# The last tile's residual row, transposes and logits by halves, and the parts of the normalised row made from the residual row

### What does this kernel compute?

```python
x = x + g1 * rms_norm(ox, attn_post_norm[l])            # x1 in the kernel
hx = rms_norm(x, ffn_pre_norm[l]) * (1 + sc2) + sh2
g_logits = (h @ w_group + b_group)                      # 4
e_logits = (h @ w_router + b_router)                    # 32
g_idx = argmax(g_logits); top_p, top_i = top_k(softmax(e_logits of that group), 2)
gate = einsum('td,edf->tef', hs, w_gate); up = einsum('td,edf->tef', hs, w_up)
return einsum('tef,efd->td', silu(gate) * up * cs[..., None], w_down)
```

### What does the change do?

For the last tile x1 is written in two halves of 512 columns, TensorE transposes four blocks after each, VectorE copies both halves of h2T, and TensorE starts the logits on the first. Tile 2's low part moves from before the last x1 to after those copies. For all tiles the float32 normalised row xn2 is no longer stored: ScalarE writes the high part from x1 and the root, and VectorE makes the rest as x1 times the root less the high part (earlier than before). The last tile's rest and low part both run on VectorE inside the routing code; before, the low part was on GpSimd. GpSimd's memsets of yH and yL wait for the last transposes alone.

```diff
             def h2_transposes(ti):
+                if ti == NT - 1:
+                    pe.wait_ge(h2T_a, ti)
+                    pe.wait_ge(h2T_d, ti)
+                    for k in range(KD):
+                        if k % 4 == 0:
+                            pe.wait_ge(x1_ready if k else x1_half, NT if k else 1)
+                        last = tr(PS[:, k // 4, (k % 4) * P:(k % 4 + 1) * P], x1[:, ti, k * P:(k + 1) * P], ident)
+                        if k % 4 == 3:
+                            last.then_inc(h2t_half, 1)
+                    return
...
             def logits(ti):
...
-                pe.wait_ge(h2T_a, ti + 1)
-                pe.wait_ge(h2T_d, ti + 1)
+                if ti < NT - 1:
+                    pe.wait_ge(h2T_a, ti + 1)
+                    pe.wait_ge(h2T_d, ti + 1)
                 w = NG + NE
                 for k in range(KD):
+                    if ti == NT - 1 and k % 4 == 0:
+                        pe.wait_ge(h2T_hi if k else h2T_lo, 1)
...
                    accum_out=ss[:, S_FFN + ti:S_FFN + ti + 1]).then_inc(ffn_sq, 1)
-                if ti == NT - 1:
-                    h2T_out(ti)
                 act.wait_ge(ffn_rstd, ti + 1)
-                if ti >= 2:
-                    act.wait_ge(rest_ready, ti - 1)
-                fn(xn2[:, ti % 2, :], x1[:, ti, :], ACT.Copy, scale=rstd[:, S_FFN + ti:S_FFN + ti + 1]).then_inc(xn2_ready, 1)
-                act.wait_ge(xn2_ready, ti + 1)
-                fn(xparts[:, 0, ti, :], xn2[:, ti % 2, :], ACT.Copy).then_inc(high_cut, 1)
+                fn(xparts[:, 0, ti, :], x1[:, ti, :], ACT.Copy, scale=rstd[:, S_FFN + ti:S_FFN + ti + 1]).then_inc(high_cut, 1)
...
+            def rest_part(ti):
+
+                dve.wait_ge(ffn_rstd, ti + 1)
+                dve.wait_ge(high_cut, ti + 1)
+                if ti:
+                    dve.wait_ge(parts_ready, ti)
+                V_.scalar_tensor_tensor(out=rest_tmp[:, :], in0=x1[:, ti, :],
+                                        scalar=rstd[:, S_FFN + ti:S_FFN + ti + 1], in1=xparts[:, 0, ti, :],
+                                        op0=ALU.mult, op1=ALU.subtract).then_inc(rest_ready, 1)
...
-                if ti:
+                if 0 < ti < NT - 1:
                     low_part(ti - 1)
                 dve.wait_ge(mix_rstd, ti + 1)
                 dve.wait_ge(mixg_ready, ti + 1)
-                V_.scalar_tensor_tensor(out=x1[:, ti, :], in0=mixg[:, :],
-                                        scalar=rstd[:, S_MIX + ti:S_MIX + ti + 1], in1=x1[:, ti, :],
-                                        op0=ALU.mult, op1=ALU.add).then_inc(x1_ready, 1)
-                if ti == NT - 1:
+                halves = (slice(0, D),) if ti < NT - 1 else (slice(0, D // 2), slice(D // 2, D))
+                for c_ in halves:
+                    V_.scalar_tensor_tensor(out=x1[:, ti, c_], in0=mixg[:, c_],
+                                            scalar=rstd[:, S_MIX + ti:S_MIX + ti + 1], in1=x1[:, ti, c_],
+                                            op0=ALU.mult, op1=ALU.add
+                                            ).then_inc(x1_ready if c_ is halves[-1] else x1_half, 1)
+                if ti < NT - 1:
+                    rest_part(ti)
                     h2T_out(ti)
-                dve.wait_ge(high_cut, ti + 1)
-                if ti:
-                    dve.wait_ge(parts_ready, ti)
-                tt(rest_tmp[:, :], xn2[:, ti % 2, :], xparts[:, 0, ti, :], ALU.subtract).then_inc(rest_ready, 1)
-                if ti < NT - 1:
-                    h2T_out(ti)
-
+
+            for n, out_ in enumerate((h2T_lo, h2T_hi)):
+                dve.wait_ge(h2t_half, n + 1)
+                cp(h2T[:, 4 * n:4 * n + 4, (NT - 1) * P:], PS[:, n, :].rearrange("p (k t) -> p k t", k=4)).then_inc(out_, 1)
+            low_part(NT - 2)
             dve.wait_ge(lg_done, NT)
...
             first_max(oh1, m1, es[:, :, :], EPG)
+            rest_part(NT - 1)
             then(V_.scalar_tensor_tensor(out=e1t[:, :, :], in0=oh1[:, :, :], scalar=NEG, in1=es[:, :, :],
...
             then(V_.memset(slotval[:, :, NE:], -1.0))
+            low_part(NT - 1)
             dve.wait_ge(pos_done, 1)
...
             G.memset(MT[:, :].bitcast(F32), 0.0).then_inc(mt_ready, 1)
-            pool.wait_ge(mid_cut, NT)
-            G.tensor_tensor(xparts[:, 2, NT - 1, :], rest_tmp[:, :], xparts[:, 1, NT - 1, :],
-                            ALU.subtract).then_inc(parts_ready, 1)
-            pool.wait_ge(h2t_done, NT)
+            pool.wait_ge(h2t_half, 2)
```

More of the change, by code:

```diff
@@ L152, in backbone_layer @@
     x1 = at("x1", [P, NT, D], F32, 168 * KB)
-    xn2 = at("xn2", [P, 2, D], F32, 184 * KB)
     acc = at("acc", [P, NT, D], F32, 96 * KB)
@@ L261, in backbone_layer @@
          grp_sq, grp_rstd, oT_ready, ont_done, mix_sq, mix_rstd, ffn_sq, ffn_rstd,
-         xn2_ready, high_cut, mid_cut, rest_ready, parts_ready, h2t_done, h2T_a, h2T_d, lg_done, gdiff, gexp_ready,
+         high_cut, mid_cut, rest_ready, parts_ready, h2t_done, h2T_a, h2T_d, lg_done, gdiff, gexp_ready,
          d21_ready, e21_ready, mask_ready, pos_done, route_ready) = map(sem, (
@@ L265, in backbone_layer @@
             "ot_done", "onat_ready", "grp_sq", "grp_rstd", "oT_ready", "ont_done", "mix_sq",
-            "mix_rstd", "ffn_sq", "ffn_rstd", "xn2_ready", "high_cut", "mid_cut", "rest_ready",
+            "mix_rstd", "ffn_sq", "ffn_rstd", "high_cut", "mid_cut", "rest_ready",
             "parts_ready", "h2t_done", "h2T_a", "h2T_d", "lg_done", "gdiff", "gexp_ready", "d21_ready",
@@ L277, in backbone_layer @@
         row_zero = sem("row_zero")
+        x1_half, h2t_half, h2T_lo, h2T_hi = map(sem, ("x1_half", "h2t_half", "h2T_lo", "h2T_hi"))
         xc_ready, xta_out, ctxt_done, gain_in = map(sem, ("xc_ready", "xta_out", "ctxt_done", "gain_in"))
@@ L1151, in one_round @@
                 expert_pair(it0 + PAIRS - 1, more=False)
-            act.wait_ge(h2T_a, NT)
+            act.wait_ge(h2T_a, NT - 1)
+            act.wait_ge(h2T_hi, 1)
             one_round(0)
```

### What does the profiler show before the change?

The page is one execution under the profiler, slowest core; times in us unless marked ns, Lnnn a source line. Parts: engine busy times, 40 slices in busy tenths (PEclk is TensorE's granted clock), DMA queues, the critical chain, the costliest instruction groups (busy, mean ns, idle before and its releaser), DMA issues.

```text
span 936.1 us, 13843 instructions
## 1 busy us (share of the span) xinstructions
PE 878.7 (94%) x5283; PEld 469.3 (50%) x5283; DVE 405.2 (43%) x743; ACT 255.8 (27%) x529; POOL 46.8 (5%) x71
## 2 busy tenths in 40 slices
PE   3999999799999999859999999999999999999996
PEld 2445546555666545445455445544554455445533
DVE  2117444666777613463334433443344334433435
ACT  4034222566666435321110111011101110111002
POOL 2102011000000001130000000000000000000002
PEclk9999999999999999959999999999999999999999
DMA  9986423400000270168999999999999999999982
GB/s 329 384 310 208 151 70 111 179 2 1 1 1 1 91 270 1 47 223 299 355 396 389 396 397 393 390 397 397 391 392 397 397 389 395 397 395 388 397 322 91
DMA packets 104585, 246.68 MB, mean 264 GB/s; under 512 B 5844, under 2 KB 6044, under 8 KB 104552
## 3 DMA queue, kind: packets, MB, share of 16 engines
q1 hardware_dynamic: 103712, 244.36, 69.5%
q0 software_dynamic: 528, 1.28, 0.5%
q10 hardware_dynamic: 312, 0.60, 0.2%
HBM read 244.13 MB, written 2.10 MB: 263 GB/s over the span
## 4 chain that ended last, share of the span: by engine, by line
PE 90%; DVE 4%; ACT 3%; issue 2%; DMA 1%; POOL 0%; SPq 0%; ACTq 0%; DVEq 0%
PE PS L825 24%; PE PS L881 12%; PE PS L801 9%; PE PS L596 6%; PE PS L737 6%; PE PS L511 5%; PE PS L689 4%; PE PS L813 4%; PE PS L814 3%; PE PS L673 3%; PE PS L461 2%; PE PS L654 2%; ACT Pb L1062 2%; PE PS L675 1%; PE PS L655 1%
## 5 line engine op out<-in xcount | busy, mean ns | idle before, releaser
L825 PE MATMUL PS<-slot,xT 128*64 128x512 f32 x1024 | 226.2, 594 | 0.1
L825 PEld LDWEIGHTS PS<-slot,xT 128*64 128x64 f32 x1024 | 72.0, 137 | 142.2 <-issue 142.2
L1515 DVE TENSOR_TENSOR acc<-PS,acc 128x512 f32<-128x512 f32 x128 | 79.3, 682 | 99.6 <-PE PS L814 99.6
L881 PE MATMUL PS<-slot,hidT 128*64 128x512 f32 x512 | 113.4, 595 | 0.8 <-DVE hidT L1525 0.8
L1132 ACT ACTIVATE xT<-PS,modcol 128x128 f32<-128x128 f32 x64 | 24.0, 455 | 260.5 <-PE PS L801 260.5
L801 PE MATMUL PS<-M,xparts 128*128 128x128 bf16 x1536 | 93.0, 222 | 1.5 <-DVE M L1489 1.5
L801 PEld LDWEIGHTS PS<-M,xparts 128*128 128x128 bf16 x1536 | 89.1, 99 | 5.8 <-issue 5.6
L881 PEld LDWEIGHTS PS<-slot,hidT 128*64 128x64 f32 x512 | 35.3, 137 | 66.5 <-issue 64.0
L1530 DVE TENSOR_TENSOR yL<-PS,yH 128x512 fp32r<-128x512 f32 x32 | 22.1, 691 | 102.2 <-ACT yH L1145 100.5
L596 PE MATMUL PS<-win,hT 128*128 128x512 f32 (+1 forms) x160 | 57.7, 511 | 0.0
L1062 ACT ACTIVATE Pb<-PS,nm 128x768 f32<-128x768 f32 (+2 forms) x64 | 52.3, 818 | 19.4 <-DVE nm L1362 18.7
(11 more groups left out here) (217 smaller groups left out, 966.3 us busy)
## 6 DMA issues: line engine op xcount, KB each, us to landing
slot<-in_w_gate SPq DMA_DIRECT2D x128, 512.0 KB, 11.3
slot<-in_w_up SPq DMA_DIRECT2D x128, 512.0 KB, 11.5
slot<-in_w_down SPq DMA_DIRECT2D x64, 1024.0 KB, 11.9
mslot<-in_w_mod SPq DMA_DIRECT2D x12, 2048.0 KB, 10.0
win<-in_w_in SPq DMA_DIRECT2D x8, 768.0 KB, 15.7
wout<-in_w_out SPq DMA_DIRECT2D x1, 4096.0 KB, 12.8
xin<-in_x SPq DMA_DIRECT2D x2, 1024.0 KB, 6.5
x<-in_x SPq DMA_DIRECT2D x1, 2048.0 KB, 7.8
```

What stands on the lines that cost most here:

```text
L825: last = mm(PS[CAP * e:CAP * (e + 1), 3 + m, :], xT[:, k, CAP * e:CAP * (e + 1)], slot[j][:, e, k % 4, :], start=(k == 0), stop=(k == KD - 1))
L881: last = mm(PS[CAP * e:CAP * (e + 1), 6 + n, :], hidT[:, f, CAP * e:CAP * (e + 1)], down_slot(4 + f // 2)[:, e, f % 2, n * 512:(n + 1) * 512],
L1515: tt(a, PS[:, (5, 6, 7, 0, 1, 5, 6, 7)[s], :], a, ALU.add).then_inc(acc_added, 1)
```

### How long did it take before?

| | |
|---|---|
| time, median of 3 | 935.52 us (934.99 to 936.28) |
| the profiled execution | 937.87 us, span 936.1 us |
| TensorE busy, share of the span | 878.7 us, 94% |
| VectorE, ScalarE, GpSimd busy | 405.2, 255.8, 46.8 us |
| granted clock, mean | 0.983 |
| 385 to 399 us, 399 to 406, 406 to 425: TensorE busy | 10.01, 5.57, 10.25 us |
| the same, granted clock | 1.00, 0.50, 0.65 |
| first pair's gather (L801): start, length | 415.19 us, 7.51 us |
| 440 to 480 us: TensorE busy, DMA share | 40.00 us, 0.99 |
| low part of tile 2 (L1381, VectorE): start, length | 395.93 us, 1.22 us |
| ms of the last tile's second root (L1617): start, length | 400.41 us, 0.19 us |
| logits of an earlier tile (L758) in the chain of waits: start, length | 383.78 us, 1.71 us |
| logits of tile 2: end | 395.0 us |
| start of lg (L1419) | 405.68 us |
| VectorE idle before slotval (L1462), for TensorE's positions | 0.49 us |

### What did the forecast say?

TensorE waits for one chain from the mixed row's root to the gather, then TensorE and DMA are nearly full. Terms -3.2 to -4.3, -1.66, +2.0 give -2.9 to -4.0, taken as -3.3: 932.2 us, range 930.7 to 934.0.

### Did it help?

The kernel needs nearly the same time, 0.32% less.

| | before | after |
|---|---|---|
| median of 13 runs each | 936.49 us (934.99 to 938.36) | 933.78 us (932.33 to 935.29) |
| ratio, 95% interval | | 0.9968 (0.996 to 0.9975) |
| profiled execution, span | 937.87 us, 936.1 us | 934.16 us, 932.4 us |

A forecast was written before the change was run, and what follows sets the result against it.

The forecast's parts named there:

- The 3.2: Low end of the gain up to lg: logits at the half clock, ending at about 402.5; before, lg began at 405.68.
- the prediction's way to slower: Clock falls anyway (2.7 gained to lg), 1.84 stays, inserted operations cost 2.5, gather +2.0: 937.3 us; chance of slower 0.03.
- The price of the clock: Last transposes and logits: 1.97 and 3.60 us at clock 0.50; an earlier tile's logits at 1.00 took 1.71.
- the prediction's full-clock case: Logits end at 400.6, but low part 2 and the last row's root hold lg until about 401.4.
- the prediction's other terms: In the routing: 1.66 gained on VectorE's equality, +2.0 for the two inserted wide VectorE operations (+1.28 and +0.73).

The follow-up runs named there:

- e1t: Not a run: a later routing step, after the equality and ahead of slotval; starts 17.70 us after mix_tmp before the change, 14.79 after.
- the long and the short filling: Changed kernel plus filling matmuls ahead of the last transposes: long, five of 512 columns, 933.92 us; short, 512, 512 and 256 columns, 934.74 us.

### Why was the prediction right, and which step was not?

The measured outcome is a gain of 0.32% (0.25 to 0.40), about 3.0 us; forecast were 3.3. Its main cause, read in the traces, is 2.24 us off the chain from the last tile's mixed row (mix_tmp) to the first gather. Two places where VectorE and GpSimd held each other up are gone, 1.06 us ahead of x1 and 1.66 us in the routing. Overlapping x1, transposes and copies by halves gives 1.38 us. Two wide operations put into the routing take 1.87 us back. The sum, 1.06 + 1.38 + 1.66 - 1.87 = 2.23, closes. The 1.06 and the 1.38 were each measured with that one part changed; the 1.66 and the low part's share of the 1.87 (0.68) were measured together, and the rest part's 1.19 stands in the traced pair alone.

**x1 starts 1.07 us earlier because GpSimd's mean of squares (ms) is no longer slowed by VectorE's low part: right.** It measured 1.06. With the low part of tile 2 moved alone in the old kernel, ms fell from 1.25 to 0.19 us, x1 came 1.05 us earlier and the gather 1.06.

**A comparison of 16 logits a partition on VectorE took 1.84 us because GpSimd's subtraction for the last low part ran beside it: right.** It took 0.17 us in the changed kernel, 1.66 us gained. With the subtraction put back on GpSimd, where it now ran 5.5 us later in the routing, the comparison stayed short and a subtraction on 4 elements took 2.05 us instead of 0.16. The routing's slotval then started 1.20 us later after lg, which fits 1.89 less the 0.68 of the low part taken off VectorE; the kernel took 935.38 us instead of 933.78. In the old kernel a reduction of 0.17 us ran through beside the same GpSimd operation, and beside GpSimd's memset of yH the small operations took 0.17 to 0.19 us as ever. The Trainium skill (SBUF — State Buffer, section "Who interferes with whom") has this rule: a VectorE instruction with two SBUF inputs contends with a GpSimd instruction that reads SBUF, while tensor_reduce never does on trn2. By that rule, the traces agree: reduction 0.17 us, subtraction 2.05.

**The two wide operations, the rest part and the low part of the last tile on VectorE, cost 1.28 + 0.73: right.** They measured 1.19 (rest part, lg to e1t) and 0.68 (low part, e1t to slotval, where VectorE had waited 0.49 for TensorE before). The first need not have been paid in the trace that was taken: VectorE stood idle for 1.74 us before lg, from 400.07 us on, and ScalarE had the high part ready at 400.06. The rest part takes 1.28 us and would fit there; by these rows it would save up to 1.2 us (an estimate, no run tries it).

**TensorE would stand still for only 2.5 us, so the clock would hold for the transposes and perhaps the logits, and 3.2 to 4.3 us would be gained up to lg: this step failed.** TensorE stood still for 2.7 us, but the granted clock fell to 0.50 at 394.9, 1.4 us after the last matmul; in the old kernel it had fallen 3.9 us after it. Transposes and logits ran at half speed (1.94 and 3.63 us), and up to lg 2.44 us were gained. What failed was taking one trace's 3.9 us as the time that the clock bears a standstill. The 3.9 was the exception: with the low part of tile 2 moved alone the clock fell after 1.3 us, with the last low part back on GpSimd after 1.3, without the halves after 0.9. The 3.2 still had the transposes at full speed; the prediction's way to slower, with neither at full speed, had 2.7 and came nearest. The price of the clock was right. With short filling matmuls in the standstill the clock held, transposes and logits took 1.23 and 1.98 us, and lg started 7.89 us after the mixed row, where the prediction's full-clock case had 8.0 (401.4 less 393.40). It was held by the last row's root as the prediction said: the root's second operation took 1.43 us beside the low part instead of 0.54. The Trainium skill (TensorE: Matmul & The Clock Gate, Part 1) says that the watch on TensorE's activity runs freely, and that for this reason the matmul at which the clock rises differs between runs of one kernel. In these traces it is the fall that moved, from 0.9 to 3.9 us after the last matmul, with the same instructions on TensorE ahead of it.

**The gain passes through to the end: right.** From the first product with expert weights to the end both traces take 513.3 us.

**The size, in part luck.** With 2.44 us up to lg, the prediction's other terms give 2.44 + 1.66 - 2.0 = 2.1 us, and the profiled pair shows 2.24 between mixed row and gather. The median ratio stands for 3.0 (2.3 to 3.7). So about 0.8 us of the measured gain is not in the traced chain, and it nearly made up for the clock that was lost. The predicted time itself, 932.2 us, was 1.6 below the measured 933.78; 1.0 of this is that the kernel before took 936.49 us in 13 runs and 935.52 in the three that the forecast started from. Of the changed kernel's 13 runs six had a mean clock of 0.988 and spans of 930.5 to 931.3 us, seven had 0.985 or 0.986 and 932.0 to 933.5, the traced one among these. So in some runs the clock is low for a shorter time, and that may be the rest of the gain; no trace of such a run exists, so this is argued and not shown.

### What carries over to other kernels?

When an operation of a few elements takes microseconds, look at what the other engine of the pair VectorE and GpSimd does at that moment: here 0.17 and 0.16 us became 1.84 and 2.05 beside GpSimd's subtraction of two SBUF tiles, and GpSimd's 0.19 became 1.25 beside VectorE's. An operation off the chain can so lengthen the chain: moving VectorE's low part, after which VectorE still stood idle for 0.71 us, gained 1.06 us. Before wide work is put between small operations of a chain, look for idle time of that engine just ahead: 1.19 us were paid here for the rest part, with 1.74 us idle before lg. Count a gain that hangs on TensorE's clock across a short standstill as a chance, not as a term: in this stage the clock fell 3.9, 1.4, 1.3, 1.3 and 0.9 us after the last matmul in five traces of nearly the same program.

### What was not expected of the hardware?

The clock did not come back during the logits. In the changed kernel TensorE was busy from 396.3 to 401.8 us with eight transposes and then 16 matmul passes of 36 columns, the latter for 3.63 us, and the clock stayed at 0.50; it came back in the gather, at 415.4 us.

Where it comes back makes the first gather's length: the same 96 matmuls took 7.51 us before and 7.35 after, 6.76 with the low part moved alone, 8.31 with it on GpSimd, 8.11 without halves, 7.47 and 8.04 with the long and the short filling. The shortest of them had the clock back 2.6 us after its start, the longest 5.9 us. That is 1.5 us between kernels that do the same in it. Low stretches elsewhere add to it: the traced run of the kernel before was at 0.50 for another 3.4 us in the attention, from 177.1 us on, which no other trace here shows, and lost about 1.2 us there. Such differences may be a good part of why runs of one kernel differ, as its mean clock goes with its time: with the kernel before, runs of a mean clock of 0.983 took 937.3 us in the mean (12 runs) and runs of 0.987 took 935.8 (8 runs). A change of 1 us in such a kernel is measured in the trace, from a fixed event to the gather's start, and hardly by its median.
